# The first expert pair's down product ahead of the next pair's tokens, and the final norm's weights loaded behind the last expert

## The edit

In the first pair, PE now does both transposes and both down products and then picks the tokens of pair 1; that picking waits for the copies of pair 0's down results out of the banks (the second argument of `tokens` is 1 and no longer 0). ScalarE in the first pair does both silus and the copies of the results first, and then copies the picked tokens. The loads of `gf` and `gf_s` are issued by ScalarE after its part of the last pair.

```diff
--- before.py
+++ after.py
@@ -1969,17 +1969,19 @@
                 if first:
                     sample_logits()
                 turn_over(0, n)
-                if ahead:
+                if ahead and not first:
                     tokens(n + 1, n, i)
                 if first:
                     pe.wait_ge(E["slc"], 3)
                 turn_over(1, n)
                 if ahead:
-                    pe.wait_ge(E["xgT"], 4 * n + 8)
+                    pe.wait_ge(E["xgT"], 4 * n + (4 if first else 8))
                 if last:
                     pe.wait_ge(F["hsc"], 2)
                 down(0, n)
                 down(1, n)
+                if first:
+                    tokens(n + 1, n + 1, i)
 
             pair(0, True, True, i=1)
             with pe.Fori(0, EXP_PAIRS // 2 - 1) as m:
@@ -2019,34 +2021,36 @@
                 gv = bank[2 * k + 1][:, 0:256].rearrange("p (j s) -> p j s", j=2)
                 nc.scalar.activation(si[k][:, :, :], gv[:, :, 0:SLOTS], ACT.Silu).then_inc(E[f"si{k}"], 1)
 
-            def pair(n, ahead, last=False):
+            def pair(n, ahead, last=False, first=False):
                 if last:
                     act.wait_ge(F["hs"], 1)
                     nc.scalar.activation(h_s[:, :], bank[4][:, 0:P], ACT.Copy).then_inc(F["hsc"], 1)
                     nc.scalar.activation(g_s[:, :], bank[4][:, P:P + 2], ACT.Copy).then_inc(F["hsc"], 1)
                 silu(0, n)
-                if ahead:
+                if ahead and not first:
                     tokens(n + 1)
                 silu(1, n)
                 act.wait_ge(E["y1"], n + 1)
                 wait_past(act, E["yst1"], 16 * n)
                 for i in range(2):
                     nc.scalar.activation(ys[1][:, i * 512:(i + 1) * 512], bank[6 + i][:, :], ACT.Copy).then_inc(E["yc1"], 1)
+                if first:
+                    tokens(n + 1)
 
             def lone_pair(n):
                 tokens(n)
                 pair(n, False)
 
+            act.wait_ge(E["sr2"], 1)
+            nc.scalar.activation(r2[:, :, :], r2[:, :, :], ACT.Exp).then_inc(E["sr2e"], 1)
+            pair(0, True, first=True)
+            with act.Fori(1, EXP_PAIRS - 1) as n:
+                pair(n, True)
+            pair(EXP_PAIRS - 1, False, True)
             act.dma_start(gf[:, :], a["norm_final_g"].rearrange("(a d) -> a d", a=1).to_broadcast([P, D])).then_inc(E["gf"], 16)
             gsrc = a["norm_final_g"].rearrange("(o c d) -> o c d", o=1, d=P)
             for n in range(NB):
                 act.dma_start(gf_s[n * KC:(n + 1) * KC, :], gsrc.rearrange("o c d -> (o c) d")).then_inc(F["gfs"], 16)
-            act.wait_ge(E["sr2"], 1)
-            nc.scalar.activation(r2[:, :, :], r2[:, :, :], ACT.Exp).then_inc(E["sr2e"], 1)
-            pair(0, True)
-            with act.Fori(1, EXP_PAIRS - 1) as n:
-                pair(n, True)
-            pair(EXP_PAIRS - 1, False, True)
             extra_pairs(act, lone_pair)
 
             act.wait_ge(F["sums"], 1)
```

## What the kernel has to compute

```python
gate = g1 * jax.nn.softmax(v2, axis=-1)          # top-1 group, top-2 experts in it
h = jax.nn.silu(jnp.einsum('td,edf->tef', u, w_gate)) * jnp.einsum('td,edf->tef', u, w_up)
h = h * comb[:, :, None].astype(h.dtype)         # comb: the gates of each token's experts
return jnp.einsum('tef,efd->td', h, w_down)      # D_MODEL 2048, D_EXPERT 256
...
y_prompt = rms_norm(hp, norm_final_g)
y_sample = rms_norm(hs, norm_final_g)
```

## The kernel as it stood

| what | value |
|---|---|
| time, median | 1518.41 us |
| the profiled execution: its own time, and its span | 1516.05 us, 1514.3 us |
| PE / VectorE / ScalarE busy, share of the span | 87% / 44% / 15% |
| first gate and up product of the experts starts | 994.97 us |
| gate and up load of pair 1 issued (first expert, second expert) | 1003.81 us, 1016.22 us |
| down loads of pair 1 issued, from | 1029.94 us |
| 1060 to 1165 us: DMA share, rate | 1.01, 425 GB/s |
| loads of the norm's weights, on ScalarE's queue from 994.79 us | 1024 KB and 8 of 8 KB |

### Profiler output for the unedited kernel

One profiled execution on the slowest core, in us unless ns is written; L12 is line 12 of the kernel. 1 busy time (PEld: TensorE's weight loads), 2 busy tenths in 40 slices (PEclk: granted clock), 3 DMA queues, 4 the chain that ended last, 5 costly groups with the idle time before them and its releaser, 6 DMA issues. The chain is left out here.

```text
span 1514.3 us, 26133 instructions
## 1 busy us (share of the span) xinstructions
PE 1315.7 (87%) x8622; PEld 870.3 (57%) x8622; DVE 673.4 (44%) x4778; ACT 233.6 (15%) x453; POOL 75.4 (5%) x119
## 2 busy tenths in 40 slices
PE   7999788889789899856899987789999999999992
PEld 4678455566556566533667743466666565655561
DVE  4437855676676675677846466021000100000004
ACT  2111002112212212213011021101111010111011
POOL 1000000000000000001000001001100010001000
PEclk8899989899999999976999998979999999999997
DMA  9776999999999999999999989999999999999984
GB/s 302 248 260 229 385 397 391 396 383 381 382 377 390 383 379 392 387 405 398 351 403 402 401 320 390 399 414 379 422 428 428 427 424 423 422 419 414 416 341 178
DMA packets 170382, 570.39 MB, mean 377 GB/s; under 512 B 17401, under 2 KB 75562, under 8 KB 156954
## 3 DMA queue, kind: packets, MB, share of 16 engines
q1 hardware_dynamic: 145616, 541.70, 91.4%
q10 hardware_dynamic: 21762, 22.58, 4.3%
q0 software_dynamic: 2896, 4.86, 0.9%
HBM read 558.26 MB, written 15.67 MB: 379 GB/s over the span
## 5 line engine op out<-in xcount | busy, mean ns | idle before, releaser
L128 DVE CUSTOM_DVE_ANT_0 ws<-ws,xgT 128x128 f32<-128x128 f32 x1792 | 387.8, 284 | 204.7 <-DMA ws<-in_cache_fox_k 186.0
L979 PE MATMUL bank<-xn,ws 128*128 128x264 f32 x1152 | 289.9, 407 | 10.5 <-DMA ws<-in_w_in 10.5
L979 PEld LDWEIGHTS bank<-xn,ws 128*128 128x128 f32 x1152 | 223.0, 199 | 110.9 <-issue 54.8
L1912 PE MATMUL bank<-ws,xgT 128*64 128x256 f32 x1024 | 231.4, 386 | 16.7 <-DMA ws<-in_w_expert_up 12.1
L1914 PE MATMUL bank<-ws,xgT 128*64 128x256 f32 x1024 | 231.5, 386 | 0.0
L964 PE MATMUL bank<-ws,PR 128*32 128x512 f32 x1024 | 150.8, 668 | 78.3 <-DMA ws<-in_cache_fox_v 73.8
L1912 PEld LDWEIGHTS bank<-ws,xgT 128*64 128x64 f32 x1024 | 140.3, 139 | 104.6 <-issue 22.2
L128 DVE DVE_READ_ACCUMULATOR2_ANT Z<- 128x1 f32 x1792 | 141.8, 79 | 0.0
L1914 PEld LDWEIGHTS bank<-ws,xgT 128*64 128x64 f32 x1024 | 140.3, 139 | 0.0
L2113 DVE COPY gu<-bank 128x256 f32<-128x256 f32 x32 | 13.6, 425 | 269.4 <-PE bank L1914 269.4
L1084 PE MATMUL bank<-qo,ws 128*128 128x256 f32 x512 | 117.0, 387 | 6.2 <-DVE qo L1521 5.2
(11 more groups left out here) (433 smaller groups left out, 971.4 us busy)
## 6 DMA issues: line engine op xcount, KB each, us to landing
ws<-in_cache_sb_k SPq DMA_DIRECT2D x128, 512.0 KB, 9.1
ws<-in_cache_fox_k SPq DMA_DIRECT2D x128, 512.0 KB, 13.0
ws<-in_cache_sb_v SPq DMA_DIRECT2D x128, 512.0 KB, 9.2
ws<-in_cache_fox_v SPq DMA_DIRECT2D x128, 512.0 KB, 12.8
ws<-in_w_expert_gate SPq DMA_DIRECT2D x32, 2048.0 KB, 16.1
ws<-in_w_expert_up SPq DMA_DIRECT2D x32, 2048.0 KB, 20.0
ws<-in_w_expert_down SPq DMA_DIRECT2D x32, 2048.0 KB, 16.9
ws<-in_w_in SPq DMA_DIRECT2D x24, 2048.0 KB, 21.3
```

What stands on the lines that cost most here:

```text
L128: ins = dve.tensor_tensor_reduce(k, k, qb[:, (g * H + h) * HD:(g * H + h + 1) * HD], 1.0, 0.0, ALU.mult, ALU.add, Z[:, n % 2, g, h, t:t + 1])
L979: mm = pe.matmul(out[:, 0:T], w[:, c, m * P:(m + 1) * P], xn[:, c, :], start=(c == 0), stop=(c == KC - 1))
L1912: pe.matmul(bank[2 * k][0:SLOTS, 0:256], lhs, ws[:, wg, c * 256:(c + 1) * 256], start=(c == 0), stop=(c == KC - 1))
```

## Measured

New time over old: 1.006, so slower.

The changed kernel took 1527.41 us (median of five, 1524.84 to 1529.45) against 1518.41 us (median of five, 1514.99 to 1520.0): 9.0 us slower, ratio 1.006 with a 95% interval of 1.0042 to 1.0078. The profiled execution took 1527.41 us, its span is 1525.6 us; that of before was 1514.3 us.

What follows compares the result with a forecast made beforehand. The stream of expert weights, without slack, was taken as the bound. Gain, work in line and half clock: -1.0 + 9.0 + 1.5 = 9.5 us; with 0.5 us in the tail about 10 us, 1528 us, range 1523.5 to 1531.5.

Steps and rivals of the forecast that it cites:

- The main cause: Expert stage: pair 2's gate load waits for pair 1's gate and up, moves from 1040.57 to about 1050; DMA idle some 9 us.
- What bounds the stage: Expert stage after four pairs paced by TensorE: expert loads end each wait last; PE has slack, the weight stream none.
- The small gain: Pair 0's first down product: starts at about 1025.2 instead of 1026.24, held by its silu input; a gain of 1.0 us.
- The cost in line: Between the down product and pair 1's gate and up: copies, picking and token copy, 1.2 + 7.2 + 0.6 us.
- The clock: Before the first down product: PE idles some 7 us and then runs at half clock, adding 1.5 us.
- the norm's weights in the tail: Behind the last expert: 1.1 MB lands before its use but crosses the last store of rows, 0.5 us more.
- where the 1.1 MB saved early would go: First pair: with the norm weights gone, the stream's pause at 1028 only becomes longer.
- The other side: If pair 1's gate and up held no load up: shorter pause (1.8 us), 1.1 MB less (2.6 us), 1514; faster: 0.07.

## Review

### Why the prediction was right

It foresaw 1528 us, 9.6 us slower, and the kernel took 1527.41 us, 9.0 us slower. The mechanism held; two terms were off.

**The main cause.** The picking of pair 1's tokens, which before ran on PE while VectorE routed the sample tokens, now stands between pair 0's down product and pair 1's gate and up. So the slots that hold pair 1's gate and up weights come free later: pair 2's gate load is issued at 1050.62 us and not at 1040.57, and DMA stands idle from 1042.7 to 1051 us where it had no pause. Undoing only the other part of the change left a kernel 10.0 us slower than before; putting 10.0 us of useless products at that place into the kernel before made it 9.3 us slower, and 19.85 us of them 19.7 us.

**What bounds the stage.** The prediction took the stream of weights as the bound, with no slack, though PE is busy nearly all the time. In the chain of waits the late pairs hang on the load of the up weights, before and after (23 us from issue to use, every 31 us). In eight profiles the stretch from pair 2's gate load to the last down product was 432.2 to 433.8 us, whether the load came early or late. That constancy alone would also fit a late part bound by PE; the chain is what names the loads.

**The small gain.** The down product was expected to start at 1025.2 instead of 1026.24, because its silu waits for the routing. It started at 1025.24. The silu of the first expert ran at 1024.04, hardly earlier than before (1024.17): the picking had not been what it waited for. That the position agrees to 0.1 us is luck all the same: the experts began 3.0 us earlier in this profile than in that of before, and a lower clock early in the first pair took 2.8 us of it back. Counted from the sample tokens' logits (1016.03 before, 1015.90 after) the product starts 0.87 us earlier than before; with the reordering alone it is 0.89 us.

**The cost in line.** Expected were 1.2 us of copies, 7.2 us of picking and 0.6 us for the tokens' copy, 9.0 us. The profile has 1.23 us from the start of the copies to the picking, 7.42 us from there to the copy of the tokens, 0.55 us for that copy, and another 0.23 us before the first product of gate and up, 9.4 us.

**The clock.** Expected were 1.5 us, as PE would be idle for 7 us ahead of the product. PE was idle for 7.11 us, the granted clock was at its lower level, 1.2 GHz (0.50), from 1022 to 1028 us, and the product took 8.58 us and not 7.07. The Trainium skill (TensorE: Matmul & The Clock Gate, Part 1) says that the default state is the throttled one and that activity releases it; around this product the trace agrees, 0.50 after the pause and 1.00 at the product's end. Elsewhere in the first pair it doesn't go by recorded busy time: with the reordering alone the clock stood at 0.50 from 1008 to 1012 us with PE busy for all 4.00 us, and with the norm's weights moved alone at 1.00 there, in the same part of the work. With 6.86 us of useless products in that pause the product took 7.07 us and its result came 1.6 us sooner after the transposes. The kernel was then 7.7 us slower than before, against 10.0 us without them, with intervals that overlap.

**First term that was off: the norm's weights in the tail, put at 0.5 us.** They cost 1.7 us. The last store of rows took 4.86 us and not 3.14, because the weights were crossing it: the DMA share was 0.97 and 0.80 in the four microseconds from 1492. With that move alone the store took 4.76 us and the kernel 1.6 us more (interval 0 to 0.3%); with the reordering alone the store took 3.14 us. The Trainium skill (DMA: Bandwidth & Descriptors, Queues, rings and completion order) says that a DMA engine takes turns between the queues it has work for, a packet at a time, so a short store shares its engines with whatever is under way. The longer store beside a busy stretch is in the trace, the turns themselves are not. The step that failed is the one that looked at when the weights would land (in time for their use, which was so) and gave their crossing of the store a guess.

**Second: where the 1.1 MB saved early would go.** The prediction had it lengthen the pause at 1028. In the profile that pause stayed nearly as it was, and there is a new one at 1014 to 1016 (share 0.02), ahead of the gate and up loads of the second expert. The moved weights are not what opens it. With the reordering alone, the weights where they were, the stream pauses there too, and with the weights moved alone it doesn't, in the 2 us before those loads are issued (reordering alone, issued at 1017.96; weights alone, issued at 1014.18):

```profile
1016.00:1018.00 2.00, 2.00 (x38) 1.16 (x36) 0.18 (x1) 0.00 (x0) 0.00 (x0) 1.00 0.14 57
1012.00:1014.00 2.00, 2.00 (x26) 1.11 (x23) 0.00 (x0) 0.00 (x0) 0.00 (x0) 1.00 1.02 434
```

It goes with the clock of PE, whose products free the slots. Those loads were issued 14.0 us after the first expert's in the four of the eight profiles with the longest stretch of half clock early in the first pair, after 10.7 us in three others and after 12.4 us in that of before; only in the first four had the stream run dry. By the shares the pause was some 3.4 us long after the change and some 1.9 us with the reordering alone, an estimate, so part of the saved time may lie in it. The sum didn't change: the saving was given away, as forecast. The kernel with the norm's weights moved alone gained nothing either, though pair 2's gate load went out 2.0 us earlier in its profile; its logits were 2.0 us earlier too (the experts began 0.7 us earlier, and less time at half clock gave 1.3 us).

**The other side,** 1514 us, needed pair 1's gate and up to hold no load up. They held one, and the condition failed.

The terms of before and after in one sum: pair 2's gate load 10.05 us later in the profiles, or 10.2 us counted from the logits (9.5 forecast), 0.4 us back on the way to the last down product, 1.64 us in the tail, 11.3 us of span. The medians differ by 9.0 us, with an interval of 6.4 to 11.8 us.

### What to carry to other kernels

Work that runs in another engine's shadow is free only there; before moving it, look at what will stand behind it, and whether it delays the release of a buffer that a saturated stream of loads waits for. If so, each microsecond of lateness is a microsecond of the end, even on an engine with slack later on. Bytes taken off a stream ahead of a place where it waits anyway gain nothing, and bytes put beside a short store on the last stretch are paid at once.

### What the runs showed beyond that

The first stretch of the first pair takes up to 4.5 us more in one profile than in another, for the same instructions. From the first gate and up to the sample tokens' logits the chains have 19.8 us with the norm's weights moved alone (994.24 to 1014.00), 21.1 us before and 24.1 us with the reordering alone (993.70 to 1017.77). The windows show PE busy throughout and its clock different, first with the norm's weights alone, then with the reordering alone:

```profile
1008.00:1012.00 4.00, 4.00 (x40) 2.70 (x38) 0.23 (x1) 0.00 (x0) 0.00 (x0) 1.00 1.03 434
```

```profile
1008.00:1012.00 4.00, 4.00 (x21) 2.27 (x23) 1.15 (x4) 0.00 (x0) 0.00 (x0) 0.50 1.00 414
```

What PE did just before were the 32 products of 8 columns each that gather the samples' rows (L1941 of the kernel before: 4.40 to 4.57 us in the four profiles in which this stretch was longest, 3.67 us in the others). In four of the eight profiles, the one after among them, the whole stretch came to between 23.9 and 24.1 us, in three to between 19.6 and 19.8 us. Since what follows pair 2's gate load took the same time in all eight, this should move the end by up to 4 us, and it may be part of the spread of the times, which one profile for each kernel doesn't show; the profile of after, which began the experts 3.0 us earlier than that of before, lost all but 0.1 us of that lead here (logits at 1015.90 against 1016.03). What decides which run gets the dip stays open.
